# Two heads stacked in the key and query tiles of a sparse attention, and half of the keys made inside the attention loop

## The chip, the cores and the metric

The kernel runs on one core of a Trainium2 chip. TensorE multiplies matrices into PSUM, VectorE (DVE), ScalarE (ACT) and GpSimd (POOL) work on tiles of 128 partitions, SyncE (SP) issues most DMAs. The engines run their own instruction streams and meet through semaphores. The metric is the device time of one execution in microseconds (us); one execution was also recorded by the hardware profiler.

## The reference

One decoder layer over 1024 positions of width 1024, all in float32. What matters here is the sparse attention, 8 heads of width 64 with a shared latent of width 128:

```
c_kv  = rms_norm(a_c, kv_norm_g)                       # (S, 128)
q_lat = einsum('bshd,hdc->bshc', aq, w_uk) * 64**-0.5
# per block of 128 queries, with an indexer's top 256 causal keys selected:
logits = einsum('bthc,btkc->bthk', q_lat, kv_sel)
probs  = softmax(where(valid, logits, -inf))
o_lat  = einsum('bthk,btkc->bthc', probs, kv_sel)
y_dsa  = einsum('bshc,hcd->bshd', o_lat, w_uv)
mix    = concat([y_ret, y_dsa]) @ w_out;   x = x + rms_norm(mix, post_mix_g)
```

A retention branch gives y_ret ahead of it, and a SwiGLU FFN and a gated embedding come behind.

## The kernel before

The kernel keeps float32 accuracy with faster matmuls by splitting an operand into a high part in the type fp32r and a low part (the difference, also fp32r), and adding products of the parts. Instead of absorbing w_uk into the queries it makes keys of width 64 for each head, and instead of the latent output it makes values of width 64.

**Order of the work.** Input projection with the indexer's scores beside it, a bitwise search for the top-256 threshold on VectorE (it runs on beside later stages), retention (4 pairs of heads by 8 chunks), the retention half of the output projection (`retention_mix`, L950), the keys (`head_keys`, L869), the attention loop (L1089 to L1115), the FFN, the embedding. The order on each engine is written out by hand; semaphores count what is done.

**Keys.** For each head h, TensorE multiplies w_uk of the head by the normalised latents CKVT, as plain F32, two halves of 512 positions. WUK holds each head's 64 columns twice, so that the product has the head's key in partitions 0 to 63 and again in 64 to 127. ScalarE writes the scaled high part of all 128 partitions to KEYS_HI[h] (L1413); VectorE writes the low part of one half of the partitions (L2059) to KEYS_LO[h // 2], where two heads lie on top of each other.

**Logits.** Step t of the loop is block b = t // 8 and head h = t % 8; block b has (b + 1) * 128 keys. QST holds, for a head, the high part of the query in the head's 64 partitions and its low part in the other 64. So one matmul of full height with KEYS_HI[h] gives hi x hi + lo x hi. A second one, whose query tile (`query_zeros`, a region of FTRZ, or QZ_LAST) holds the high part and zeros in the other partitions, gives hi x lo with KEYS_LO (L907, L908). The results of successive heads alternate between `pair(0)` and `pair(1)`, two PSUM banks each, so that the logits of head t wait for the mask of head t - 2:

```
if t >= 2:
    pe.wait_ge(s["v_lm"], t - 1)
```

**The rest of a step.** VectorE adds the mask and takes the maximum (`mask_logits`, L2082), ScalarE takes the exponent (L1422), TensorE transposes the probabilities in pieces of 128 columns into `pair(2)` (L916), ScalarE copies them (L1431), and every second step TensorE multiplies two heads' probabilities by the values (L930, 64 output columns a head), every fourth it transposes the reciprocals of the sums into the same bank (L935). `pair(2)` is single: the next transposes wait for the copy. TensorE transposes head t - 2 in step t. The products of the values (`block_values`, L889) stand in steps 0 to 10, in banks 1 and 3. In step b * 8 + 12 the output projection of block b follows (L983, 16 matmul instructions); logits of the next head go ahead of it. Behind it a chain over ScalarE and GpSimd adds the retention half, normalises and makes the rows of the FFN, whose transposes (L993) go through `pair(2)` too, one block later. In the steps from 56 on ScalarE casts FFN rows (L1481) and VectorE makes their low part (L2127) between masks. In steps 8 to 31 VectorE also does nine pieces of the threshold search (`pieces_beside`, L328). `keep_clock` (L717) issues transposes of the identity whose result nobody reads.

**Queries.** ScalarE writes the query's high parts of block b + 1 in step b * 8 + 4 (four casts of 64 x 512, L1399 and L1406), GpSimd the low parts (two, L2638), and GpSimd clears the zero-padded tiles (three memsets, L2621).

Of the kernel before, what the change touches and what calls it, by code (L numbers as in the profile page):

```python
# [29 lines left out]
P = 128  # L30
# [4 lines left out]
H = 8  # L35
# [38 lines left out]
def build(nc, x, p, positions, pre_mix_g, w_in, ret_norm_g, ret_norm_b, kv_norm_g, idx_k_norm_g,  # L74
# [95 lines left out]
    WUK = sb("wuk", [P, H, 2, HD], 112)  # L170
    KEYS_HI = [sb(f"keys_hi{h}", [P, S], a, F32R) for h, a in enumerate((172, 80, 76, 84, 88, 108, 140, 200.5))]
# [7 lines left out]
    QST = [sb(f"qst{i}", [P, H, P], a, F32R) for i, a in enumerate((72, 60))]  # L179
    FTRZ = sb("ftrz", [P, KT, S], 12, F32R)  # L180
    QZ_LAST = sb("qz_last", [P, H, P], 176, F32R)
# [79 lines left out]
    def query_zeros(b):  # L261
        if b == RT - 1:
            return QZ_LAST[:, :, :]
        c = RT - 1 - b % 2
        return FTRZ[:, :, c * P:(c + 1) * P]

# [87 lines left out]
    AHEAD_FROM = H - 1 + OUT_LAG  # L354
# [22 lines left out]
    KEYS_PAIR = (2, 3, 1, 0, 2, 1, 3, 2)  # L377
# [14 lines left out]
    VALUES_AT = {0: 0, 1: 1, 3: 2, 4: 3, 6: 4, 7: 5, 9: 6, 10: 7}  # L392

    def value_bank(j):
        return bank(1 + 2 * (j % 2))
# [97 lines left out]
    def _(sp):  # L493
# [79 lines left out]
        for j in range(2):  # L573
            sp.dma_start(WUK[:, :, j, :], w_uk[0].rearrange("h c d -> c h d")).then_inc(s["load_wuk"], 16)
# [21 lines left out]
        for b in range(RT):  # L596
            if b == RT - 2:
                sp.wait_ge(s["t_lg"], (RT - 1) * H + 2)
# [110 lines left out]
    def _(pe):  # L709
# [159 lines left out]
        def head_keys(h):  # L869
            if h == 0:  # L870
                pe.wait_ge(s["load_wuk"], 16 * 2)
                pe.wait_ge(s["a_nt"], 1)
            if h < 4:
                pe.wait_ge(s["a_m0"], RT // 2 + h + 1)
            else:
                pe.wait_ge(s["v_kl"], 1 + 1 + (0, 2, 1, 4)[h - 4])
            for k0 in range(0, S, 512):
                m = pe.matmul(pair(KEYS_PAIR[h])[:, k0:k0 + 512], WUK[:, h, :, :].rearrange("p j d -> p (j d)"),  # L878
                              CKVT[:, k0 // 512, 0:512], start=True, stop=True)
            m.then_inc(s["t_kb"], 1)  # L880

        def block_values(j):

            if j == 0:
                pe.wait_ge(s["load_wuk"], 16 * 3)
            if j >= 2:
                pe.wait_ge(s["a_vt"], j - 1)
            c = j % 4 * P
            pe.matmul(value_bank(j), CKVT[:, j // 4, c:c + P], WUVR[:, :, :].rearrange("p h d -> p (h d)"),  # L889
                      start=True, stop=True).then_inc(s["t_vt"], 1)  # L890

        def logits(t):
            b, h = divmod(t, H)
            if h == 0:
                pe.wait_ge(s["v_qlo"], KT + 1 + 2 * b)
            if t < 3:
                pe.wait_ge(s["v_kl"], 1 + (4, 6, 8)[t])
            if 2 <= t < H:
                keep_clock(7, 6 if t == 2 else 3)
            if t >= 2:  # L900
                pe.wait_ge(s["v_lm"], t - 1)
            keys = (b + 1) * P
            qz = query_zeros(b)
            for k0 in range(0, keys, 512):
                k1 = min(k0 + 512, keys)
                o = pair(t % 2)[:, k0:k1]
                pe.matmul(o, QST[b % 2][:, h, :], KEYS_HI[h][:, k0:k1], start=True, stop=False)  # L907
                m = pe.matmul(o, qz[:, h, :], KEYS_LO[h // 2][:, k0:k1], start=False, stop=True)  # L908
            m.then_inc(s["t_lg"], 1)
# [108 lines left out]
        for h in range(H):  # L1018
            head_keys(h)
# [199 lines left out]
    def _(act):  # L1219
# [169 lines left out]
        def query_hi(b):  # L1389
# [3 lines left out]
            if b >= 2:  # L1393
                act.wait_ge(s["t_lg"], H * (b - 1))
            q = QST[b % 2][:, :, :].rearrange("p (m h) c -> p m h c", h=2)
            if b >= 1:
                query_hi_alone(b)
# [4 lines left out]
        def query_hi_alone(b):  # L1402
            act.wait_ge(s["p_zero"], 5 if b == 0 else 6 if b < RT - 1 else 7)
            q = query_zeros(b).rearrange("p (m h) c -> p m h c", h=2)
            for h, j in enumerate(HALF):
                sc.copy(q[j, :, h, :], AQ[j, :, b * P:(b + 1) * P])  # L1406

        def head_keys_hi(h):
            act.wait_ge(s["t_kb"], h + 1)
            if h == 0:  # L1410
# [1314 lines left out]
```

## Time and profile before

| | us |
|---|---|
| median of 3 runs (1459.29 to 1460.16) | 1459.33 |
| profiled execution | 1458.91 |
| its span, first to last instruction | 1457.2 |
| TensorE busy in it | 1395.7 (96%) |
| VectorE / ScalarE / GpSimd busy | 992.2 / 632.2 / 333.3 |

A busy share is an average over stages with different limits, so the stage that an edit touches is read by itself: a table of stretches shows what each engine did in it, the timeline shows the order and, in square brackets, how long an engine idled before an instruction and what ended that. The chain of waits follows the work that ended last back to the beginning.

### The profile page before, as it was taken

The page shows a single profiled execution, that of the slowest core. Times are in us where ns is not written, and L with a number is a line of the kernel's source. Part 1 is how long each engine was busy: PE and PEld are TensorE (multiplying, and loading weights), DVE is VectorE, ACT ScalarE, POOL GpSimd, SP SyncE. Part 2 cuts the span into 40 slices and gives each one's busy share as a digit, 9 for nine tenths or more (in the row PEclk, how much of TensorE's full clock was granted, in tenths as well). Part 3 has the DMA queues.
Part 4 walks back from the last instruction along what each step waited for, and adds up shares of the span by engine and source line. Part 5 has one row for each costly group of instructions (what it writes and reads, how often), then busy time and mean ns, then how long its engine had stood idle before and what let it go on. Part 6 is the DMA issues. An engine that isn't in the chain of part 4 may idle for free.

```text
span 1457.2 us, 19106 instructions
## 1 busy us (share of the span) xinstructions
PE 1395.7 (96%) x7001; PEld 1124.9 (77%) x7001; DVE 992.2 (68%) x1555; ACT 632.2 (43%) x1253; POOL 333.3 (23%) x391
## 2 busy tenths in 40 slices
PE   7999999999899888998999999999999999999998
PEld 6887888887776446665778888888887888888886
DVE  5748889998998573342787777777777765556543
ACT  6444543316724767785532222222222555453211
POOL 3545556702620466443000000000000000000000
PEclk9999999999999999999999999999999999999999
DMA  6322233226323012122233444455566967672111
GB/s 211 81 55 82 68 96 114 85 82 219 93 102 130 30 45 86 45 73 87 73 128 127 155 159 158 169 174 173 173 202 223 340 223 239 219 227 89 59 58 44
DMA packets 138142, 189.27 MB, mean 130 GB/s; under 512 B 13760, under 2 KB 76608, under 8 KB 138048
## 3 DMA queue, kind: packets, MB, share of 16 engines
q1 hardware_dynamic: 121216, 152.44, 32.8%
q10 hardware_dynamic: 16832, 35.61, 6.4%
q8 instruction: 56, 0.92, 0.3%
q14 instruction: 38, 0.31, 0.1%
HBM read 130.34 MB, written 57.67 MB: 129 GB/s over the span
## 4 chain that ended last, share of the span: by engine, by line
PE 80%; DVE 6%; ACT 5%; issue 4%; POOL 2%; DMA 1%; DVEq 1%; SPq 0%; ACTq 0%; POOLq 0%
PE ps L712 21%; PE ps L714 21%; PE ps L713 21%; PE ps L983 4%; PE ps L916 2%; PE ps L930 2%; PE ps L753 1%; ACT pt L1431 1%; PE ps L878 1%; ACT lm L1422 1%; DMA raw<-in_w_in 1%; DVE sc L1886 1%; PE ps L907 1%; ACT ftr L1477 1%; PE ps L993 1%
## 5 line engine op out<-in xcount | busy, mean ns | idle before, releaser
L2518 POOL TENSOR_TENSOR smf<-smf,sml 128x1 f32<-128x1 f32 x16 | 9.1, 580 | 741.3 <-DVE smf L2399 627.2
L712 PE MATMUL ps<-bh,ah 128*128 128x512 f32 x308 | 120.1, 390 | 3.0 <-DVE u2b L2252 3.0
L714 PE MATMUL ps<-bh,al 128*128 128x512 f32 x308 | 119.8, 389 | 0.0
L713 PE MATMUL ps<-bl,ah 128*128 128x512 f32 x308 | 119.8, 389 | 0.0
L712 PE MATMUL ps<-wbh,xth 128*128 128x512 f32 (+1 forms) x320 | 119.1, 372 | 0.0
L713 PE MATMUL ps<-wbl,xth 128*128 128x512 f32 (+1 forms) x320 | 118.0, 369 | 0.0
L714 PE MATMUL ps<-wbh,xtl 128*128 128x512 f32 (+1 forms) x320 | 118.0, 369 | 0.0
L2346 DVE TENSOR_TENSOR al<-ra,ah 128x512 fp32r<-128x512 f32 x77 | 53.1, 690 | 72.5 <-ACT ah L1642 72.3
L712 PE MATMUL ps<-th,ssh 128*128 128x512 f32 x240 | 93.6, 390 | 1.8 <-DVE u2b L2228 1.2
L713 PE MATMUL ps<-tl,ssh 128*128 128x512 f32 x240 | 93.4, 389 | 0.0
L714 PE MATMUL ps<-th,ssl 128*128 128x512 f32 x240 | 93.4, 389 | 0.0
L2524 POOL TENSOR_TENSOR wbl<-raw,wbh 128x512 fp32r<-128x512 f32 (+1 forms) x56 | 71.5, 1282 | 88.9 <-ACT wbh L1248 88.7
L1642 ACT CAST ah<-ra 128x512 fp32r<-128x512 f32 x77 | 47.8, 620 | 99.0 <-DMA rb<-down_sums 50.3
L2082 DVE CUSTOM_DVE_ANT_0 lm<-ps,sc 128x384 f32<-128x384 f32 (+5 forms) x48 | 42.5, 889 | 59.9 <-PE ps L916 50.2
L1517 ACT CAST ssh<-ss 128x2048 fp32r<-128x2048 f32 x20 | 38.3, 1914 | 79.3 <-DVE ss L2204 79.3
L712 PEld LDWEIGHTS ps<-bh,ah 128*128 128x128 f32 x308 | 57.8, 188 | 15.2 <-DVE u2b L2252 3.4
L714 PEld LDWEIGHTS ps<-wbh,xtl 128*128 128x128 f32 x320 | 61.0, 191 | 10.2
L712 PEld LDWEIGHTS ps<-wbh,xth 128*128 128x128 f32 x320 | 61.2, 191 | 9.0
L713 PEld LDWEIGHTS ps<-wbl,xth 128*128 128x128 f32 x320 | 61.1, 191 | 8.9
L714 PEld LDWEIGHTS ps<-bh,al 128*128 128x128 f32 x308 | 57.8, 188 | 12.1
L713 PEld LDWEIGHTS ps<-bl,ah 128*128 128x128 f32 x308 | 57.8, 188 | 12.0
L916 PE MATMUL ps<-tab,lm 128*128 128x128 f32 x288 | 45.8, 288 | 20.5 <-ACT pt L1431 15.7
(351 smaller groups left out, 3868.6 us busy)
## 6 DMA issues: line engine op xcount, KB each, us to landing
raw<-in_w_in SPq DMA_DIRECT2D x49, 256.0 KB, 3.1
wt<-in_w_ffn_down SPq DMA_DIRECT2D x44, 256.0 KB, 7.2
down_sums<-wt ACTq DMA_DIRECT2D x44, 256.0 KB, 5.1
ra<-hidden_sums SPq DMA_DIRECT2D x44, 256.0 KB, 3.0
rb<-down_sums SPq DMA_DIRECT2D x44, 256.0 KB, 4.1
raws<-in_w_ffn_gate SPq DMA_DIRECT2D x21, 512.0 KB, 4.1
raws<-in_w_ffn_up SPq DMA_DIRECT2D x21, 512.0 KB, 5.3
ret_rows<-stg SPq DMA_DIRECT2D x32, 320.0 KB, 3.5
```

Of the source, the lines that this page charges most:

```text
L712: pe.matmul(o, ah, wh, start=start, stop=False, skip_group_check=resumes)
L713: pe.matmul(o, ah, wl, start=False, stop=False, skip_group_check=resumes)
L714: return pe.matmul(o, al, wh, start=False, stop=stop, skip_group_check=resumes)
L753: m = pe.matmul(pair(1 + n % 2)[:, k0:k1], QS[:, h, (b - B0) * P:(b - B0 + 1) * P], key[:, k0:k1], start=(key is KH), stop=(key is KL))
L916: m = pe.transpose(pair(2)[:, j * P:(j + 1) * P], LM[t % 3][:, j * P:(j + 1) * P], ID)
L930: ins = pe.matmul(bank(6 + g % 2)[HALF[half], m % 2 * P:(m % 2 + 1) * P], VT[j][:, t % H * HD:(t % H + 1) * HD], PT[t % 3][:, j * P:(j + 1 ...
L983: m = pe.matmul(pair(2)[:, ds], YDT[:, k, :], WO[:, k, ds], start=(k == 0), stop=(k == NP - 1))
L1517: sc.copy(SSH[slot][:, :, :, :], SS[slot][:, :, :, :]).then_inc(s["a_gh"], 1)
L1642: sc.copy(AH[i][:, :], RWA[i][:, :]).then_inc(s["a_dhh"], 1)
L2082: v.tensor_tensor_reduce(LM[t % 3][:, 0:keys], pair(t % 2, keys), mask, -1.0, 3.0e38, ALU.add, ALU.min, cols["nmax"][:, t % 4:t % 4 + 1]). ...
L2346: v.tensor_tensor(lo[i][:, :], raw[i][:, :], hi[i][:, :].bitcast(F32), ALU.subtract)\
L2524: g_.tensor_tensor(WBL[c % 2][:, k, 0:w], RAW[raw_slot(n)][:, 0:w], WBH[c % 2][:, k, 0:w].bitcast(F32), ALU.subtract).then_inc(s["p_wlo"], 1)
```

## The change

- KEYS_HI becomes four tiles with two heads on top of each other, like KEYS_LO; WUK holds each head's columns once, and one product makes the keys of two heads.
- The products of positions 0 to 511 stay ahead of the loop, one for each pair of heads, in banks 4 to 7. Those of positions 512 to 1023 move into steps 7, 10, 13 and 15, in bank 3, with their high part on ScalarE a step later and their low part on VectorE two steps later. (Keys from 512 on are first used by block 4, step 32.)
- Query tiles QHI and QLO hold two heads on top of each other, without zeros; the zero-padded tiles and their memsets go.
- The logits of two heads are issued at once, in even steps: three passes (hi x hi, lo x hi, hi x lo), in each of them a matmul over partitions 0 to 63 into `pair(0)` and one over 64 to 127 into `pair(1)`. They wait for both masks of the pair before. At an output projection the next pair goes behind it.
- The products of the values spread over steps 0 to 22 and use bank 1 alone; two search pieces of a block move from its step 4 to its step 5.

```diff
-    WUK = sb("wuk", [P, H, 2, HD], 112)
-    KEYS_HI = [sb(f"keys_hi{h}", [P, S], a, F32R) for h, a in enumerate((172, 80, 76, 84, 88, 108, 140, 200.5))]
+    WUK = sb("wuk", [P, H, HD], 108)
+    KEYS_HI = [sb(f"keys_hi{m}", [P, S], a, F32R) for m, a in enumerate((80, 172, 76, 84))]
...
-        return 2 if t % H == 4 and t > H + 4 - 1 else int(t in (17, 25, 27))
+        return 2 if t % H == 5 else int(t in (17, 25, 27))
...
-    VALUES_AT = {0: 0, 1: 1, 3: 2, 4: 3, 6: 4, 7: 5, 9: 6, 10: 7}
+    VALUES_AT = {0: 0, 5: 1, 9: 2, 11: 3, 14: 4, 17: 5, 19: 6, 22: 7}
+    KEYS_AT_STEP = {7: 0, 10: 1, 13: 2, 15: 3}
...
-        for j in range(2):
-            sp.dma_start(WUK[:, :, j, :], w_uk[0].rearrange("h c d -> c h d")).then_inc(s["load_wuk"], 16)
+        sp.dma_start(WUK[:, :, :], w_uk[0].rearrange("h c d -> c h d")).then_inc(s["load_wuk"], 16)
...
+        def head_keys(m, half):
...
+            elif half == 1 and m >= 1:
+                pe.wait_ge(s["v_kl"], 1 + keys_at(m - 1, 1))
+            pe.matmul(key_bank(m, half), WUK[:, 2 * m:2 * m + 2, :].rearrange("p h d -> p (h d)"), CKVT[:, half, 0:512],
+                      start=True, stop=True).then_inc(s["t_kb"], 1)
...
+        def pair_logits(u):
+            b, m = divmod(u, NP)
...
+            if u >= 1:
+                pe.wait_ge(s["v_lm"], 2 * u)
+            keys = (b + 1) * P
+            passes = ((QHI[b % 2], KEYS_HI[m]), (QLO[b % 2], KEYS_HI[m]), (QHI[b % 2], KEYS_LO[m]))
+            for k0 in range(0, keys, 512):
+                k1 = min(k0 + 512, keys)
+                for i, (q, k) in enumerate(passes):
+                    for h, j in enumerate(HALF):
+                        ins = pe.matmul(pair(h)[:, k0:k1], q[j, m, :], k[j, k0:k1], start=(i == 0), stop=(i == 2))
+            ins.then_inc(s["t_lg"], 1)
...
-            if t <= AHEAD_FROM:
-                logits(t)
-            elif t + 1 < STEPS and at_block(t, OUT_LAG) is None:
-                logits(t + 1)
+            if t < STEPS and t % 2 == 0 and at_block(t - 2, OUT_LAG) is None:
+                pair_logits(t // 2)
+            if 2 <= t < H:
+                keep_clock(7, 3)
...
+            if t in KEYS_AT_STEP:
+                head_keys(KEYS_AT_STEP[t], 1)
             if at_block(t, OUT_LAG) is not None:
-                if t + 1 < STEPS:
-                    logits(t + 1)
                 out_projection(at_block(t, OUT_LAG), 0)
                 out_projection(at_block(t, OUT_LAG), 1)
+                if t + 2 < STEPS:
+                    pair_logits(t // 2 + 1)
...
-            for h, j in enumerate(HALF):
-                ins = sc.copy(q[j, :, h, :], AQ[j, :, b * P:(b + 1) * P])
-            ins.then_inc(s["a_qhi"], 1)
+            sc.copy(QHI[b % 2][:, :, :], AQ[:, :, b * P:(b + 1) * P]).then_inc(s["a_qhi"], 1)
...
+        def head_keys_lo(m, half):
+            dve.wait_ge(s["a_kh"], 1 + keys_at(m, half))
+            ks = KEY_HALF[half]
+            v.scalar_tensor_tensor(KEYS_LO[m][:, ks], key_bank(m, half), HD ** -0.5, KEYS_HI[m][:, ks].bitcast(F32),
+                                   ALU.mult, ALU.subtract).then_inc(s["v_kl"], 1)
...
-            dve.wait_ge(s["t_lg"], t + 1)
+            dve.wait_ge(s["t_lg"], t // 2 + 1)
```

## Rows read from the trace of the kernel before

**Rows 1.** The page's chain that ended last, by engine.
```profile
PE 80%; DVE 6%; ACT 5%; issue 4%; POOL 2%; DMA 1%; DVEq 1%; SPq 0%; ACTq 0%; POOLq 0%
```

**Rows 2.** Stretches: length, busy (x instructions) by engine, granted clock, DMA share, GB/s.
```profile
471.00:488.60 17.60, 15.74 (x100) 10.59 (x100) 6.05 (x33) 15.53 (x52) 2.54 (x2) 1.00 0.00 0
488.60:510.60 22.00, 16.88 (x94) 9.78 (x93) 14.60 (x31) 14.08 (x38) 15.25 (x9) 1.00 0.14 49
510.60:537.60 27.00, 22.05 (x124) 13.44 (x123) 19.85 (x31) 18.65 (x42) 17.47 (x12) 0.94 0.18 59
...
591.50:621.50 30.00, 28.25 (x214) 20.46 (x213) 9.43 (x20) 22.56 (x40) 16.70 (x13) 1.00 0.16 54
621.50:653.80 32.30, 30.56 (x237) 22.29 (x236) 13.50 (x25) 25.85 (x45) 15.78 (x12) 1.00 0.28 82
```

**Rows 3.** Timeline ahead of the loop: start, us, engine, line, operation [idle before].
```profile
454.73 13.89 PE L878 MATMUL ps<-ckvt,wuk 128*128 128x512 f32 x32
...
456.64 1.02 ACT L1413 ACTIVATE keys_hi<-ps 128x1024 fp32r<-128x1024 f32 x1 [0.70 <-PE ps L878]
...
457.78 1.22 DVE L2059 SCALAR_TENSOR_TENSOR keys_lo<-ps,keys_hi 64x1024 fp32r<-64x1024 f32 x1 [0.76 <-ACT keys_hi L1413]
...
470.98 0.29 DVE L2082 CUSTOM_DVE_ANT_0 lm<-ps,tri 128x128 f32<-128x128 f32 x1
```

**Rows 4.** Timeline of TensorE in the retention stage, one turn of its loop.
```profile
346.50 0.27 PE L808 MATMUL ps<-tab,rp 128*128 128x128 f32 x1
346.61 0.27 PE L809 MATMUL ps<-tab,rp 128*128 128x128 f32 x1
346.72 0.39 PE L816 MATMUL ps<-rp 128*128 128x128 f32 x2
347.03 0.49 PE L827 MATMUL ps<-qkt 64*128 64x128 f32 x4
347.46 0.49 PE L839 MATMUL ps<-rst,qkt 128*128 128x128 f32 x2
347.78 0.61 PE L841 MATMUL ps<-rp,st 128*128 128x128 f32 x4
348.23 0.27 PE L808 MATMUL ps<-tab,rp 128*128 128x128 f32 x1
```

**Rows 5.** Timeline of TensorE, logits of one head of block 7.
```profile
635.64 0.48 PE L907 MATMUL ps<-keys_hi,qst 128*128 128x512 f32 x1
635.96 0.40 PE L908 MATMUL ps<-keys_lo,qz_last 128*128 128x512 f32 x1
...
636.42 0.39 PE L908 MATMUL ps<-keys_lo,qz_last 128*128 128x512 f32 x1
```

**Rows 6.** Timeline of TensorE, two waits in blocks 1 and 2.
```profile
500.76 0.44 PE L916 MATMUL ps<-tab,lm 128*128 128x128 f32 x2 [1.77 <-ACT pt L1431]
...
507.32 0.44 PE L907 MATMUL ps<-keys_hi,qst 128*128 128x384 f32 x1 [1.77 <-DVE sml L2082]
```

**Rows 7.** Timeline of TensorE, transposes of block 5 and what stood before them.
```profile
608.60 1.09 PE L993 MATMUL ps<-tab,fn 128*128 128x128 f32 x8
...
610.79 0.87 PE L916 MATMUL ps<-tab,lm 128*128 128x128 f32 x6 [0.29 <-ACT ftr L1477]
...
617.95 0.98 PE L916 MATMUL ps<-tab,lm 128*128 128x128 f32 x7 [1.00 <-ACT pt L1431]
```

**Rows 8.** Timeline of TensorE and VectorE in the steps from 56 on.
```profile
646.36 0.44 PE L935 MATMUL ps<-tab,ydt 128*128 128x128 f32 x2
...
647.76 0.69 DVE L2127 TENSOR_TENSOR ftl<-ftr,fth 128x512 fp32r<-128x512 f32 x1 [1.47 <-ACT fth L1481]
...
648.37 1.22 DVE L2082 CUSTOM_DVE_ANT_0 lm<-ps,sc 128x1024 f32<-128x1024 f32 x1
```

**Rows 9.** A line's instructions (ns min/median/max), and a row of all waits, 454 to 690.
```profile
L1399 ACT CAST qst<-aq x16: 614/617/622, 420.1 to 621.7; 64x512 fp32r<-64x512 f32 x16
...
ACT mxa L1461 <- PE ps L983: 30.1, 15, 3.8
```

More of the change, by code:

```diff
@@ L353, in build @@
     OUT_LAG = 5
-    AHEAD_FROM = H - 1 + OUT_LAG
     ADD_LAG, SQ_LAG, FN_LAG, FT_LAG = (OUT_LAG + i for i in (2, 3, 4, 5))
@@ L390, in build, with key_bank, keys_at @@
     tp_at = {u: n for n, u in enumerate(tp_use)}
-    VALUES_AT = {0: 0, 1: 1, 3: 2, 4: 3, 6: 4, 7: 5, 9: 6, 10: 7}
-    def value_bank(j):
-        return bank(1 + 2 * (j % 2))
+    VALUES_AT = {0: 0, 5: 1, 9: 2, 11: 3, 14: 4, 17: 5, 19: 6, 22: 7}
+    KEYS_AT_STEP = {7: 0, 10: 1, 13: 2, 15: 3}
+    KEY_HALF = (slice(0, 512), slice(512, S))
+    def key_bank(m, half):
+        return bank(4 + m if half == 0 else 3)
+    def keys_at(m, half):
+        return NP * half + m + 1
     def pairs_done(t):
@@ L867, in tp_free @@
                 pe.wait_ge(s["a_tp"], tp_at[use])
-        def head_keys(h):
-            if h == 0:
+        def head_keys(m, half):
+            if half == 0 and m == 0:
                 pe.wait_ge(s["load_wuk"], 16 * 2)
                 pe.wait_ge(s["a_nt"], 1)
[L873 to L880, printed above, removed]
+                pe.wait_ge(s["a_m0"], RT - 2)
+            elif half == 1 and m >= 1:
+                pe.wait_ge(s["v_kl"], 1 + keys_at(m - 1, 1))
+            pe.matmul(key_bank(m, half), WUK[:, 2 * m:2 * m + 2, :].rearrange("p h d -> p (h d)"), CKVT[:, half, 0:512],
+                      start=True, stop=True).then_inc(s["t_kb"], 1)
@@ L882, in block_values @@
         def block_values(j):
[L884 to L887, printed above, removed]
+            if j >= 1:
+                pe.wait_ge(s["a_vt"], j)
             c = j % 4 * P
-            pe.matmul(value_bank(j), CKVT[:, j // 4, c:c + P], WUVR[:, :, :].rearrange("p h d -> p (h d)"),
+            pe.matmul(bank(1), CKVT[:, j // 4, c:c + P], WUVR[:, :, :].rearrange("p h d -> p (h d)"),
                       start=True, stop=True).then_inc(s["t_vt"], 1)
[L892 to L901, printed above, removed]
+        def pair_logits(u):
+            b, m = divmod(u, NP)
+            if m == 0:
+                pe.wait_ge(s["v_qlo"], KT + 1 + b)
+            if u == 0:
+                pe.wait_ge(s["a_m0"], RT)
+                pe.wait_ge(s["v_kl"], 1 + keys_at(0, 0))
+            elif u == 1:
+                pe.wait_ge(s["v_kl"], 1 + keys_at(NP - 1, 0))
+            elif u == NPAIRS // 2:
+                pe.wait_ge(s["v_kl"], 1 + keys_at(NP - 1, 1))
+            if u >= 1:
+                pe.wait_ge(s["v_lm"], 2 * u)
@@ L1017, in _ @@
             retention_mix(b, range(NP))
-        for h in range(H):
-            head_keys(h)
+        for m in range(NP):
+            head_keys(m, 0)
         def gate_up_half(slot, half, first=False, parts=(0, 1)):
@@ L1393, in query_hi, with head_keys_hi @@
             if b >= 2:
[L1394 to L1397, printed above, removed]
-            for h, j in enumerate(HALF):
-                ins = sc.copy(q[j, :, h, :], AQ[j, :, b * P:(b + 1) * P])
-            ins.then_inc(s["a_qhi"], 1)
[L1402 to L1410, printed above, removed]
+                act.wait_ge(s["t_lg"], NP * (b - 1))
+            sc.copy(QHI[b % 2][:, :, :], AQ[:, :, b * P:(b + 1) * P]).then_inc(s["a_qhi"], 1)
+        def head_keys_hi(m, half):
+            act.wait_ge(s["t_kb"], keys_at(m, half))
+            if half == 0 and m == 0:
                 act.wait_ge(s["t_m0"], RT)
                 act.wait_ge(s["v_y"], NP)
-            sc.mul(KEYS_HI[h][:, :], pair(KEYS_PAIR[h]), HD ** -0.5).then_inc(s["a_kh"], 1)
+            sc.mul(KEYS_HI[m][:, KEY_HALF[half]], key_bank(m, half), HD ** -0.5).then_inc(s["a_kh"], 1)
         def exponent(t):
@@ L1434, in read_values @@
             act.wait_ge(s["t_vt"], j + 1)
-            sc.copy(VT[j][:, :], value_bank(j)).then_inc(s["a_vt"], 1)
+            sc.copy(VT[j][:, :], bank(1)).then_inc(s["a_vt"], 1)
         def spread_roots(g):
@@ L1569, in _ @@
             read_retention_mix(b)
-        for h in range(H):
-            if h == 3:
-                query_hi_alone(0)
-            head_keys_hi(h)
+        for m in range(NP):
+            head_keys_hi(m, 0)
         for t in range(STEPS + TAIL):
@@ L2065, in _ @@
             search_step(SEARCH_B, m, JUNKM)
-        for h in range(H):
-            head_keys_lo(h)
+        for m in range(NP):
+            head_keys_lo(m, 0)
         def mask_logits(t):
```

52 lines of the change are left out of this document (13 added, 39 removed).

## The prediction

> **What bounds the kernel now.** The page's chain of waits comes first: TensorE carries 80% of the path [rows 1], so a stage is worth what its TensorE order is worth. The table by stage comes second. It shows the attention loop, 471 to 684 us, as the one long stretch where TensorE is not full: 15.7 of 17.6, 16.9 of 22.0, 22.1 of 27.0, 28.3 of 30.0 and 30.6 of 32.3 us busy in its successive pieces [rows 2]. Early pieces have 2 to 5 us of idle TensorE each, late pieces under 2. Third is the timeline ahead of the loop [rows 3]: the keys of all eight heads, 32 matmul instructions, run from 454.73 for 13.89 us, and VectorE masks the first logits at 470.98. VectorE's own earlier work ended at 457.02 (its first key part starts at 457.78 after 0.76 idle). So some 12 us here are key making that nothing else covers. Everything after the loop waits for the loop, not for a clock or a load, so a shift of the loop should reach the end whole.
>
> **Keys ahead of the loop.** One F32 512-column instruction takes 13.89/32 = 0.434 us [rows 3]. The change leaves 4 products (8 instructions) ahead: TensorE is done at 454.73 + 3.5 = 458.2. ScalarE is free at 455.94 (it started its first key read at 456.64 after 0.70 idle) and follows TensorE; a read of 1024 columns takes 1.02, of 512 about 0.6 (estimate: half and a fixed part), so the fourth is in SBUF near 459.0. VectorE's low part falls from 1.22 for 1024 columns to about 0.69 for 512 (the 128x512 subtraction in [rows 8]), starts at 457.1 and ends its fourth near 459.8. First mask: 459.9 instead of 470.98, **-11.1 us**. Bounds: 1.22 kept for each low part, starting at 457.1, gives 462.0 (-9.0); low parts hidden altogether gives 458.9 (-12.1).
>
> **The pair's logits.** Before, a head of 1024 keys takes four matmuls: the second starts 0.32 after the first, then one each 0.23 (635.96 to 636.42 is two) [rows 5]. So a head costs 0.32 + 3 x 0.23 = 1.01 and a pair 2.02. After, a pair needs three passes per 512 columns if the two 64-row matmuls share the array. The retention scores show such matmuls: four of them span 0.49 us, exactly as long as the two full-height ones behind them [rows 4]. They do share it: 6 x 0.23 = 1.38. But the same rows show a price. One turn of that loop, from 346.50 to 348.23, takes 1.73 us. It streams 1 + 1 + 2 + 2 + 2 + 4 = 12 steps of 0.11 (346.50 to 346.61 is one; the four 64-row matmuls are two steps), 1.3 us. So 0.4 is lost, and the turn holds one change from full height to 64 rows and one back. I put all of it on the two changes, 0.2 each: the 64-row group takes 0.43 to its follower for what streams in 0.22. Bounds for a pair: 0 (the loss belongs to the weight loads of these short F32 forms) and 0.6. A pair then costs 1.38 + 0.4 = 1.78.
>
> The Trainium skill, TensorEngine Tiling (Array Packing), section Theoretical Speedup, puts the gain at up to 2x for a small dimension of 64 or less; by that alone the pair would cost 1.38. The same page, section Key Properties, says that changing the tiling mode drains TensorE, without a price; by that the 0.4 stays. Rows 4 agree with both.
>
> Over the loop: one pass fewer for 4 pairs x 4608 columns x 0.449 ns (0.23/512) = -8.3 us; the extra 0.09 at the start of a head goes twice per pair, 32 x 0.18 = -5.8; two mode changes per pair, 32 x 0.4 = +12.8. TensorE's logits are worth **-1.3 us** in all, far less than a quarter of them. It is inside the terms below: about -0.24 a pair at 1024 keys, nothing at 512, +0.16 at 128.
>
> **The order of the steps.** I walk the loop from the end of one output projection to the end of the next.
>
> First mask to the first projection: six products of values followed the first mask before, now three of values and two of keys: one less, -0.87. The small blocks pay +0.1 to +0.16 for each of seven pairs, +0.9, and the second pair can only start when both masks of the first are done, +0.6. **+0.6**; bounds -1.5 to +2.
>
> Block 1 takes in three products of values and two of keys, 5 x 0.87 = 4.3. Of these, the two nearest to the projection fall into a gap that exists (1.77 us, transposes waiting for ScalarE, which waits for the row sums on GpSimd [rows 6]). The other three are on the path: **+2.6**. Its other wait, 1.77 on a search piece of VectorE [rows 6], stays: the next pair now waits for two masks behind the piece instead of one. Bounds 0 to +5.
>
> Block 2 takes one product, in the same kind of gap. Its searches now follow odd heads and lie under the projection; I expect the wait of nearly 2 us that a piece makes to go, and 0.7 to come back from a wait described next. **-1.2**; bounds -3 to +1. The granted clock of that piece is 0.94 [rows 2]; if the fall does not recur, the lower end is right.
>
> Blocks 3 to 5: before, every transpose had logits between it and the next, which hid ScalarE's copy, except at the projection step: there 1.00 us is lost [rows 7]. After, the pair's logits hide it there. But the next pair is issued right behind the projection, and so two transposes then stand side by side: 0.9 lost instead of 1.0. And behind the FFN row transposes (608.60) the next transposes came at 610.79, with a head's logits in that gap and 0.29 of idle [rows 7]; now nothing lies in it and about 1.2 is lost. Per block +0.3 to +0.8 from that, against 0 to -0.9 from logits and the small waits between pairs: 0, +0.1, -0.4, **-0.3** together; bounds -6 to +4.
>
> Block 6 meets the **new wait** that I weigh most. In the last eight steps VectorE makes one low row part after each mask, and that waits for ScalarE's cast, which stands behind the read of the normaliser sums: 646.36, 647.76 and 648.37 are the sums' transposes, the low part and the next mask [rows 8]. One head ahead, TensorE could go on with another head. Now the pair of heads 60 and 61 waits for the mask of 59: 648.37 + 1.22 + 0.1 is 3.3 us behind the transposes at 646.36, while TensorE has 1.0 us of other work. 2.3 lost, and 0.4 for the later start of the part before: **+2.7**; bounds 0 to +4. Queued behind it are the last transposes and the projection of block 6.
>
> Tail: the last pair delays the first transposes by 0.5 and the rest is ScalarE's chain: **+0.5**; bounds -1 to +1.
>
> **Costed at nothing.** ScalarE's query casts fall from four of 0.617 to one per block [rows 9]. They stand in the projection step, where ScalarE waits for TensorE anyway, 30.1 us in 15 waits [rows 9]; without that cover the saving would be 1.9 us a block, which only block 0 could use and which I have put into its lower bound. GpSimd's two subtractions become one and three memsets go: its queue waits for those casts. The half-size key weights load earlier than needed. On SP only one load goes and one wait changes its count. Moved key products on their own queues: ScalarE +0.6 and VectorE +0.69 each, four times, beside TensorE's 0.87; behind them the next exponent and mask, which the pair's lead covers.
>
> **Sum.** -11.1 + 0.6 + 2.6 - 1.2 - 0.3 + 2.7 + 0.5 = -6.2. The profiled execution took 1458.91 us (span 1457.2), so 1452.7; the median of the runs is 0.4 higher, 1459.33, so **1453.1, told as 1453.0**.
>
> **Rivals.**
> *Mode changes are cheap.* If a change from transposes costs nothing, 0.4 goes for the 20 pairs of blocks 3 to 7, where TensorE is nearly full: -8, and with a little from block 2 about 1444. For it: rows 4 are one place, with other shapes. Against it: the loss is there on both sides of that group. The speedup section named above would give this time.
>
> *The gain is given back.* Two masks before each pair, on a VectorE that is busy 19.9 of 27 us in block 2 [rows 2], cost another 3 to 6 us, or the moved products find no gap: 1456.4 to 1462. For it: three of my terms are new waits. Against it: late pieces use VectorE 9.4 of 30 us [rows 2].
>
> *The two heads do not run at once.* 3 further passes for each pair: 3 x 4 x 4608 x 0.449 ns = +24.8 on TensorE, of which 20 on the path of the fuller blocks: 1473, **slower than before**. It decides from the point where a quarter (6.2/24.8) of the second head's streaming is not overlapped. For it: the shape here is fp32r and the trace has 64-row matmuls only in F32. Against it: rows 4.
>
> **How the numbers follow.** My case 0.50 (1448 to 1456.4), cheap mode changes 0.28 (below 1448), given back 0.14, not at once 0.08. A measurement of this kernel tells about 0.2% from no change, 2.9 us: faster 0.78, same 0.14, slower 0.08. Front bounds of 9.0 to 12.1 and the waits' bounds reach 1443 and 1459; about two in ten are left out.
>
> **What would show it.** Right: first mask near 460; two logits matmuls starting together, 0.23 per pass; 0.2 us between transposes and logits; first projection some 10.5 us earlier, the second 8, the last 5 to 8; a wait of TensorE for VectorE near the end of block 6. Wrong: logits matmuls 0.23 apart one by one; the first projection less than 8 us earlier; no wait in block 6; or a loop that gets shorter block by block.

## The result, and the profile after

The changed kernel took 1450.39 us (median of 4 runs, 1449.32 to 1452.05) against 1459.74 for the kernel before (4 runs): ratio 0.9942, interval 0.9928 to 0.9956. The forecast was 1453.0. (Run again beside other runs of the kernel before, it took 1453.36, ratio 0.9957; the experiments show where the two differ.) The profiled execution took 1449.32 us, its span 1447.6, which is 9.6 less than before; the prediction's steps said 6.2 less.

The page's chain by engine, after:

```profile
PE 56%; DVE 3%; issue 3%; ACT 3%; DMA 1%; POOL 0%; SPq 0%; ACTq 0%; DVEq 0%; POOLq 0%
```

These shares add up to only 66% (those of [rows 1] to 99%), so this chain was followed back over less of the span, and its 56% can't be set beside 80%. What compares is the busy time: TensorE's fell from 1395.7 to 1385.3 us, by 10.4, a little more than the span, and stays at 96%.

The stretches after, cut as in [rows 2] from one output projection to the next (length, busy time and instructions by engine, granted clock, DMA share, GB/s):

```profile
459.40:475.40 16.00, 15.48 (x108) 8.97 (x107) 6.57 (x33) 13.04 (x47) 1.27 (x1) 1.00 0.37 143
475.40:500.30 24.90, 22.37 (x112) 11.15 (x110) 13.53 (x35) 14.02 (x39) 12.58 (x8) 0.93 0.12 43
500.30:524.90 24.60, 20.83 (x136) 11.96 (x134) 18.91 (x29) 16.25 (x39) 16.75 (x11) 1.00 0.19 65
...
578.50:608.10 29.60, 27.25 (x229) 19.10 (x227) 9.39 (x20) 20.30 (x37) 14.45 (x11) 1.00 0.16 54
608.10:642.10 34.00, 29.79 (x255) 21.02 (x252) 11.98 (x22) 24.18 (x41) 14.50 (x11) 1.00 0.27 79
```

The reader is to see three things. The piece up to the first projection has 0.5 us of idle TensorE where [rows 2] had 1.9. The next piece is longer than before and holds a stretch at the lower of the two clock levels (1.2 instead of 2.4 GHz). The piece of block 6, the last shown, has 4.2 us of idle TensorE instead of 1.7.

Ahead of the loop, in the timeline that answers to [rows 3]:

```profile
454.57 3.59 PE L871 MATMUL ps<-ckvt,wuk 128*128 128x512 f32 x8
...
455.67 0.60 ACT L1397 ACTIVATE keys_hi<-ps 128x512 fp32r<-128x512 f32 x1
...
456.39 1.42 DVE L2041 SCALAR_TENSOR_TENSOR keys_lo<-ps,keys_hi 128x512 fp32r<-128x512 f32 x2 [1.50 <-ACT keys_hi L1397]
...
458.83 0.69 DVE L2041 SCALAR_TENSOR_TENSOR keys_lo<-ps,keys_hi 128x512 fp32r<-128x512 f32 x1 [0.17 <-ACT keys_hi L1397]
459.44 0.28 DVE L2064 CUSTOM_DVE_ANT_0 lm<-ps,tri 128x128 f32<-128x128 f32 x1
```

The first mask starts at 459.44 where it started at 470.98: 11.5 us of key making are gone from in front of the loop.

One pair of 1024 keys, which answers to [rows 5] (TensorE's timeline, a row groups the two heads' matmuls as x2):

```profile
621.77 0.98 PE L909 MATMUL ps<-tab,lm 128*128 128x128 f32 x7
622.69 0.50 PE L901 MATMUL ps<-keys_hi,qhi 64*128 64x512 f32 x2
623.02 0.40 PE L901 MATMUL ps<-keys_hi,qlo 64*128 64x512 f32 x2
...
623.95 0.39 PE L901 MATMUL ps<-keys_lo,qhi 64*128 64x512 f32 x2
624.27 0.98 PE L909 MATMUL ps<-tab,lm 128*128 128x128 f32 x7
```

A pass is 0.23 us for two heads, six of them 1.38; from the end of the last transpose before (621.77 + 7 x 0.11 = 622.54) to the first one behind is 1.73. So 0.35 go beyond the streaming (forecast 1.78 and 0.4).

The waits of TensorE that the change brought, from its timeline (in brackets the idle time and what ended it):

```profile
489.37 2.08 PE L871 MATMUL ps<-ckvt,wuk 128*128 128x512 f32 x2 [1.38 <-DVE keys_lo L2041]
...
598.21 0.88 PE L909 MATMUL ps<-tab,lm 128*128 128x128 f32 x6 [1.10 <-ACT ftr L1461]
...
637.55 0.50 PE L901 MATMUL ps<-keys_hi,qhi 64*128 64x512 f32 x2 [1.98 <-DVE sml L2064]
...
1115.84 0.50 PE L707 MATMUL ps<-bh,ah 128*128 128x512 f32 x1 [3.76 <-DVE u2b L2234]
```

The first is the last key product, which waits for the bank that the product before it used. The second and third were forecast (1.2 and 2.3). The last lies 440 us behind the loop, at the turn from the FFN's up products to its down products; it was 2.98 before.

### The profile page after: what moved, and what is told of

Read it like the earlier page. It is cut to its first block, busy times and chain, and to the rows that moved or that the text cites. A ratio compares the mean times of both kernels' runs of the same rounds, so it can differ in the third digit from the quotient of the medians.

```text
span 1447.6 us, 19218 instructions
## 1 busy us (share of the span) xinstructions
PE 1385.3 (96%) x7078; PEld 1112.9 (77%) x7078; DVE 979.7 (68%) x1554; ACT 612.6 (42%) x1229; POOL 322.1 (22%) x381
## 4 chain that ended last, share of the span: by engine, by line
PE 56%; DVE 3%; issue 3%; ACT 3%; DMA 1%; POOL 0%; SPq 0%; ACTq 0%; DVEq 0%; POOLq 0%
PE ps L707 15%; PE ps L709 15%; PE ps L708 15%; PE ps L976 3%; PE ps L909 2%; PE ps L923 2%; PE ps L901 2%; ACT pt L1415 1%; ACT ftr L1461 1%; PE ps L1164 0%; PE ps L986 0%; ACT lm L1406 0%; DVE tl L2167 0%; DMA rb<-in_w_ffn_down 0%; DVE wt L2322 0%
## 5 line engine op out<-in xcount | busy, mean ns | idle before, releaser
L709 PEld LDWEIGHTS ps<-bh,al 128*128 128x128 f32 x308 | 57.8, 188 | 12.1
```

The source lines that it names most:

```text
L709: return pe.matmul(o, al, wh, start=False, stop=stop, skip_group_check=resumes)
```

## The experiments

Each run below is the changed kernel with one edit. The starts of the eight output projections cut its trace into the same pieces, so an edit's effect is read in its own piece, and the ratio to the kernel before says what reached the end. Kernels that ran together share their runs of the kernel before: the first four rows 1459.52 us (11 runs), the next four 1458.39 (15 runs), the last two 1457.19 (9 runs). Block 1 is the piece from the first to the second projection, and so on; block 7 is the one to the last.

| kernel | median us (runs) | ratio to before, interval | first, second, last projection |
|---|---|---|---|
| changed, again | 1453.36 (6) | 0.9957, 0.9943 to 0.9972 | 475.47, 501.64, 675.89 |
| e1_key16 | 1453.20 (5) | 0.9959, 0.9947 to 0.9971 | 475.38, 499.64, 672.34 |
| e2_rows | 1447.72 (6) | 0.9922, 0.9907 to 0.9936 | 475.48, 499.54, 669.49 |
| e3_both | 1449.33 (6) | 0.9939, 0.9925 to 0.9952 | 475.41, 499.69, 670.85 |
| e4_ahead | 1450.99 (5) | 0.9950, 0.9937 to 0.9964 | 476.87, 498.10, 672.10 |
| e5_headmajor | 1450.40 (2) | 0.9950, 0.9932 to 0.9968 | 475.37, 500.23, 672.99 |
| e7_values | 1461.64 (5) | 1.0033, 1.0021 to 1.0046 | 484.88, 508.96, 682.23 |
| e8_casts | 1455.50 (11) | 0.9984, 0.9968 to 1.0000 | 477.64, 501.75, 677.15 |
| e9_rows_ahead | 1447.75 (5) | 0.9926, 0.9912 to 0.9939 | 478.99, 500.21, 671.25 |
| e10_rows_again | 1449.15 (5) | 0.9943, 0.9930 to 0.9955 | 475.29, 501.48, 672.66 |

**The changed kernel again.**

> The changed kernel itself, as the measure for the runs beside it. All theories: about 1450 us; projections of the loop starting near 475.4, 500.3, 524.9, 550.8, 578.5, 608.1, 642.1 and 672.9 us, with TensorE waiting 1.38 us for VectorE's low key part before the last moved key product, a clock fall right there, and 1.98 us for a mask before the pair of heads 60 and 61.

The median came 3 us above what was expected. Its profile has a span of 1452.2, 4.6 more than the first, with the same instructions. Up to the first projection the two agree within 0.1 us. Block 1 is 1.30 longer, block 6 1.55, and all other pieces of the loop agree within 0.03; another 1.7 came behind the loop, where the clock fell too. Block 1 in it:

```profile
475.50:501.60 26.10, 23.58 (x111) 11.79 (x109) 13.52 (x34) 14.03 (x39) 12.55 (x8) 0.87 0.12 41
```

The clock is 0.87 where the first profile had 0.93: twice as long at 1.2 GHz behind the wait of 1.38. In block 6 the passes behind the wait of 1.98 are 0.43 apart instead of 0.23:

```profile
638.99 0.74 PE L901 MATMUL ps<-keys_hi,qhi 64*128 64x512 f32 x2 [1.98 <-DVE sml L2064]
639.52 0.63 PE L901 MATMUL ps<-keys_hi,qlo 64*128 64x512 f32 x2
639.95 0.63 PE L901 MATMUL ps<-keys_lo,qhi 64*128 64x512 f32 x2
```

So one kernel differs from execution to execution by whether the clock falls behind its waits, and such a difference can be as large as an edit's effect.

**The last key product one step later.**

```diff
-    KEYS_AT_STEP = {7: 0, 10: 1, 13: 2, 15: 3}
+    KEYS_AT_STEP = {7: 0, 10: 1, 13: 2, 16: 3}
```

> The last of the four moved key products goes from step 15 to step 16; nothing else. Theory A (the wait of 1.38 us for the low part of the product before, and the 3.4 us at half clock that begin in it, are a cost of the placement): the distance from the first projection to the second falls from 24.9 to about 22.3 us, the clock doesn't fall in block 1, and the total is 2 to 3 us lower than the changed kernel's. Rival B (block 1 is paced by the row chain over ScalarE and GpSimd, and the idle merely moves): the distance stays above 24 us and the total within 1 us.

The wait of 1.38 is gone, block 1 took 24.26 instead of 24.87 at a clock of 1.00, and the time did not move, as rival B had it. A new wait stands at the end of the block:

```profile
497.63 0.44 PE L901 MATMUL ps<-keys_hi,qhi 64*128 64x384 f32 x2 [2.02 <-DVE sml L2064]
```

The next kernel, which leaves block 1 as it was and in whose profile the clock held there, took 24.06 with the wait of 1.38 in it. So by itself the wait costs nothing (later waits take it up); the fall behind it does, 0.8 us in the first profile and 2.1 in the second. In the seven profiles whose key products and values stand as in the changed kernel the clock fell there in five (not in e2 and e8); in the four with the last product moved (e1, e3, e4, e9) in none.

**Row parts two at a time.** VectorE's low row parts of the last eight steps stand behind every second mask, so that none stands between the two masks of a pair.

```diff
-            if STEPS - H <= t < STEPS:
+            if STEPS - H <= t < STEPS and t % 2 == 1:
+                rows_lo(0, t - 1 - (STEPS - H))
                 rows_lo(0, t - (STEPS - H))
```

> In the last eight steps VectorE makes its two low row parts of a pair of steps after the second mask instead of one after each mask. Theory A (a pair's logits wait for a mask that stands behind a low row part): the wait of 1.98 us before heads 60 and 61 goes, the distance from the sixth projection to the seventh falls from 33.9 to about 32 us, and the total is 1.5 to 2 us lower. Rival B (the tail is ScalarE's chain anyway, or the low parts become late for the FFN): the seventh projection is earlier, but the last one and the total move by less than 0.7 us.

VectorE's timeline in the changed kernel:

```profile
632.45 1.22 DVE L2064 CUSTOM_DVE_ANT_0 lm<-ps,sc 128x1024 f32<-128x1024 f32 x1
...
635.66 0.69 DVE L2109 TENSOR_TENSOR ftl<-ftr,fth 128x512 fp32r<-128x512 f32 x1 [1.98 <-ACT fth L1465]
636.27 1.22 DVE L2064 CUSTOM_DVE_ANT_0 lm<-ps,sc 128x1024 f32<-128x1024 f32 x1
```

and with the edit:

```profile
631.75 1.22 DVE L2064 CUSTOM_DVE_ANT_0 lm<-ps,sc 128x1024 f32<-128x1024 f32 x1
...
632.89 1.22 DVE L2064 CUSTOM_DVE_ANT_0 lm<-ps,sc 128x1024 f32<-128x1024 f32 x1
```

Two masks of one pair were 3.82 us apart, because the row part between them waited for ScalarE's cast; now they are 1.14 apart. The wait of 1.98 is gone and block 6 took 32.50 instead of 33.91. This is the mechanism that the prediction gave for its new wait. The time came 5.6 us below the changed kernel run again, where 1.5 to 2 were expected. At the last projection this profile is 3.4 ahead of the first: 1.4 from block 6, 0.8 from block 1, where the clock held, and 1.3 from block 7.

**Both edits.**

> Both edits of the two runs before together. Theory A: the effects add, 3.5 to 5 us below the changed kernel, about 1446 us. Rival B: what the first gives is given back before the second acts, or the second before the end; not more than 2 us below.

The time is 4.0 us below the changed kernel run again, as theory A had it, but 1.6 above e2_rows, so the two gains did not add. Block 6 took 32.52, as in e2; block 7 took 30.75, with a fall of the clock behind a wait of 1.74, where e2, with the same wait and no fall, had 29.56. (Without the row parts' edit that block took 30.86 to 30.88 in the first profile, c0, e1, e5 and e8.) So 1.4 us in block 6 are the edit's, and what it gives in block 7 hangs on the clock.

**All keys ahead of the loop.**

```diff
-    KEYS_AT_STEP = {7: 0, 10: 1, 13: 2, 15: 3}
+    KEYS_AT_STEP = {}
...
-        return bank(4 + m if half == 0 else 3)
+        return bank(4 + m)
...
-        for m in range(NP):
-            head_keys(m, 0)
+        for half in range(2):
+            for m in range(NP):
+                head_keys(m, half)
```

(the same two loops for the high and low parts on ScalarE and VectorE)

> All eight half products of the stacked keys are made ahead of the loop again, in banks 4 to 7 twice; none stands in the steps. It undoes the moving and keeps the stacking and the logits of two heads. Theory A (ahead of the loop nothing covers a product, in the steps half of it is covered): first mask 3.3 to 3.6 us later, near 463; first projection 1.5 to 1.9 us later than 475.4, since two products leave the steps before it; second projection 2 to 3 us earlier than 500.3, since two products and the wait for the last of them leave block 1. So the total ends 2 to 3 us below the changed kernel's. Rival B (the gain ahead of the loop is the moving's own and lasts): the total is 1.5 to 3.5 us above.

```profile
453.99 7.03 PE L871 MATMUL ps<-ckvt,wuk 128*128 128x512 f32 x16
```

The first mask started at 462.29 instead of 459.44, 2.9 later, and the products themselves had started 0.6 earlier than in the first profile (453.99, not 454.57). Counted from their start, the first mask comes after 8.3 us instead of 4.9: the four products cost 3.4 in front, as theory A had it. Of that, 1.4 came back by the first projection, where two products fewer stand, and block 1 took 21.23, 3.64 less than in the first profile and 2.8 less than in e2_rows, where the clock held too. Counted from the first key product, the second projection comes after 44.1 us instead of 44.9 in e2_rows; a stretch at the lower clock in block 7, which took 32.18 instead of 30.86, took back more than that. Neither theory's total came: 0.9950 lies between the two ratios of the changed kernel. So moving the second half of the keys into the loop, a part of the change, gains nothing: the 3.4 that it saves in front it pays in blocks 0 and 1.

**The three passes of one head, then of the other.**

```diff
-                for i, (q, k) in enumerate(passes):
-                    for h, j in enumerate(HALF):
+                for h, j in enumerate(HALF):
+                    for i, (q, k) in enumerate(passes):
```

> The six matmuls of a pair's 512 columns in another order: three passes of the one head, then three of the other, instead of the heads by turns. Same work, same mode. Theory A (two 64-row matmuls overlap only with a neighbour of the other half of the array): five steps of 0.23 instead of three per 512 columns, so a full pair of block 7 takes 2.6 instead of 1.7 us, TensorE gets 16.5 us more over the loop, and the total is 10 to 15 us higher. Rival B (TensorE looks ahead past matmuls of its own half): starts stay in pairs and the total within 1 us.

```profile
592.34 0.51 PE L901 MATMUL ps<-keys_hi,qhi 64*128 64x512 f32 x2
592.67 0.41 PE L901 MATMUL ps<-keys_hi,qlo 64*128 64x512 f32 x2
592.90 0.40 PE L901 MATMUL ps<-keys_lo,qhi 64*128 64x512 f32 x2
```

Nothing changed: every projection within 0.1 us of the first profile. In the program three matmuls of head 0 stand ahead of head 1's first, yet the trace shows two first passes together, the second 10 ns behind the first (3 in the changed kernel, where the program has them side by side), and so on through the pair. A record does not name its head; that the second is head 1's follows from the program, where the only other one with these tiles and 512 columns stands fourth. The theory that the order in the program decides which heads overlap falls. The Trainium skill, TensorEngine Tiling (Array Packing), section Key Properties, says that tiles operate independently and that different tiles can execute weight loads and matmuls in parallel. This trace agrees.

**The price of a mode change.** In the four pairs of block 3 a transpose of full height, whose result nobody reads, stands behind the first and the second pass.

```diff
+                    if b == 3 and i < 2:
+                        keep_clock(3, 1)
```

> In the four pairs of block 3, one full-height transpose of 128 columns (of the identity, into an unused bank) stands behind the first and behind the second pass. Theory A (a change between full height and 64 rows costs about 0.2 us each way): each insertion lengthens the pair by 0.11 + 0.4 = 0.5 us, so the first pass to the third is about 1.5 us apart instead of 0.57. Rival B (no cost of the change; only the transpose and the load of its weights): 0.11 to 0.22 per insertion, first pass to third under 1.05.

The same pair without (changed kernel) and with:

```profile
531.95 0.50 PE L901 MATMUL ps<-keys_hi,qhi 64*128 64x512 f32 x2
532.28 0.40 PE L901 MATMUL ps<-keys_hi,qlo 64*128 64x512 f32 x2
532.52 0.39 PE L901 MATMUL ps<-keys_lo,qhi 64*128 64x512 f32 x2
532.84 0.66 PE L909 MATMUL ps<-tab,lm 128*128 128x128 f32 x4
```

```profile
533.35 0.51 PE L901 MATMUL ps<-keys_hi,qhi 64*128 64x512 f32 x2
533.78 0.33 PE L715 MATMUL ps<-tab 128*128 128x128 f32 x1
534.04 0.51 PE L901 MATMUL ps<-keys_hi,qlo 64*128 64x512 f32 x2
...
535.17 0.66 PE L911 MATMUL ps<-tab,lm 128*128 128x128 f32 x4
```

0.89 became 1.82: 0.465 for each inserted transpose, which itself streams 0.11 as in [rows 4]. So a change to full height and back costs 0.35 here; theory A had 0.4. That any inserted operation with weights of its own costs this does not hold in block 0 of the kernel before, where the same kind of transpose stands among logits of full height:

```profile
471.77 0.28 PE L908 MATMUL ps<-keys_lo,ftrz 128*128 128x128 f32 x1
471.88 0.30 PE L916 MATMUL ps<-tab,lm 128*128 128x128 f32 x1
472.02 0.49 PE L720 MATMUL ps<-tab 128*128 128x128 f32 x3
```

There the starts are 0.11 to 0.14 apart for 128 columns each, so a change of operation within one height adds less than 0.1. TensorE's extra 4 x 0.93 = 3.7 us lengthened the loop by 1.55 in the pieces of these pairs; the rest lay in waits. One run took 1454.89, beside 1458.46 for the kernel before.

**The values back in steps 0 to 10,** in bank 1 alone as the change has it.

```diff
-    VALUES_AT = {0: 0, 5: 1, 9: 2, 11: 3, 14: 4, 17: 5, 19: 6, 22: 7}
+    VALUES_AT = {0: 0, 1: 1, 3: 2, 4: 3, 6: 4, 7: 5, 9: 6, 10: 7}
```

> The products of the values go back to steps 0 to 10, all in bank 1; the rest is the changed kernel. Theory A (spreading them took three products off the way to the first projection and filled gaps behind it): first projection 2 to 3 us later than 475.4; of that 1 to 2 us come back in blocks 1 and 2; total 0.5 to 1.5 us above. Rival B (in the first steps ScalarE sets the pace, and its reads of the values cost as much as TensorE's products): first projection 3 to 5 us later, total 2 us above or more.

Much dearer than either theory had it: the first projection came 9.5 us later, and all later pieces are as before within 1. TensorE's timeline ahead of it has six rows of this kind, 3.3 us in all:

```profile
460.83 1.75 PE L879 MATMUL ps<-wuvr,ckvt 128*128 128x512 f32 x2 [1.43 <-ACT vt L1419]
...
473.85 1.13 PE L879 MATMUL ps<-wuvr,ckvt 128*128 128x512 f32 x2 [0.84 <-ACT vt L1419]
```

With one bank, each product waits until ScalarE has copied the one before. The waits, four products more in front of the projection (3.5 us at 0.87) and a stretch at the lower clock behind the first wait (up to 1.7) make 8.5 of the 9.5. So the wider spacing of the values is not shown to be an extra gain of the change: it is what a single bank for them needs. No run here gives them two banks in the changed kernel.

**Four casts of queries instead of one,** from block 1 on (the first two into a tile that nobody reads).

```diff
-            sc.copy(QHI[b % 2][:, :, :], AQ[:, :, b * P:(b + 1) * P]).then_inc(s["a_qhi"], 1)
+            for q in (SCRQ, QHI[b % 2]):
+                for j in HALF:
+                    ins = sc.copy(q[j, :, :], AQ[j, :, b * P:(b + 1) * P])
+            ins.then_inc(s["a_qhi"], 1)
```

> ScalarE makes four query casts of 64 x 512 per block again from block 1 on; two of them go to a place that nobody reads. Theory A (they stand beside the output projection, where ScalarE waits for TensorE): the loop loses up to 2 us ahead of the first projection, where there is no projection at step 4 to hide them, and nothing behind it; total 0 to 1.5 us above. Rival B (ScalarE's relief is what made the later blocks shorter): 0.5 us or more in each block, total 3 us above or more.

The time rose to 0.9984 of before, 4.5 and 5.1 us above e4 and e5, which share its runs of the kernel before. That is rival B's size, but not its places. From first mask to first projection it took 16.81 instead of 15.94, and block 3 took 28.55 instead of 25.92. The other blocks agree within 0.1 or, in block 1, are shorter because the clock held. Its timeline over the engines shows the places:

```profile
464.66 1.24 ACT L1396 CAST scrq<-aq 64x512 fp32r<-64x512 f32 x2
465.91 1.25 ACT L1396 CAST qhi<-aq 64x512 fp32r<-64x512 f32 x2
...
467.88 0.33 PE L910 MATMUL ps<-tab,lm 128*128 128x128 f32 x1 [0.64 <-ACT pt L1422]
...
528.76 2.27 POOL L2622 TENSOR_TENSOR qlo<-aq,qhi 128x512 fp32r<-128x512 f32 x1 [6.56 <-ACT qhi L1396]
...
537.77 1.06 ACT L1458 ACTIVATE jb<-mxs 128x1024 uint8<-128x1024 f32 x1 [1.77 <-POOL mxs L2634]
...
540.15 0.66 PE L910 MATMUL ps<-tab,lm 128*128 128x128 f32 x4 [2.35 <-ACT pt L1422]
```

In block 0 the transposes wait for a copy that stands behind the casts on ScalarE. In block 3 the wait was 1.27 in the changed kernel; the casts reach it through GpSimd. Its low part of the queries starts 3.5 us later (528.76 instead of 525.30, of which 1.6 is the shift of the loop), the sum behind it later too, ScalarE waits for that sum 1.77 instead of 0.69, and its next copy with it. The lower clock followed (some 1.5 us of the 2.6). The kernel before, with its four casts, had no such delay: that block took 25.94 there. The rest lies in front of the loop and in the down products, at the lower clock, and no run here shows that the casts cause it.

**The row parts and the keys ahead, together, and the row parts again.**

> Both edits: row parts two at a time in odd steps, and all eight half products of the keys ahead of the loop. Theory: the two stretches are apart, so the gains add. Second projection near 498.1 (as with the keys ahead alone), block 6 about 32.5 long and block 7 about 29.6 (as with the row parts alone), last projection 669.5 - 1.4 = 668.1, and 1.4 us less than the row parts alone in the same call: ratio to before 0.991. Rival: the loop's gain does not reach the end, because TensorE's wait for VectorE in the down stage and the half clock behind it grow with it: last projection at 668.1 too, but the time within 0.7 us of the row parts alone.

> The row parts two at a time, once more, as the neighbour of the kernel with both edits: 0.992 of before, as in the first run (0.9907 to 0.9936), last projection near 669.5. Rival: the first run's distance from the changed kernel came from where the half clock fell, and this one comes out at 0.994 to 0.996.

Together they are 1.40 us below the row parts alone, as the sum has it, and the last projection is 1.41 earlier. But the intervals of the two overlap, and the agreement is partly chance: the second projection came at 500.21 instead of 498.1, because a lower clock ahead of the loop (0.83 in 405 to 425 us, 0.91 in e4) made the start late, and its neighbour lost as much at a lower clock in block 1. The row parts alone came out at 0.9943, as the rival said: part of the first run's lead was the clock, and 1.4 us in block 6 are the edit's (32.50, 32.52, 32.52 and 32.52 in four profiles). The version with both has 1447.75 us beside 1457.19 before; that it is better than the row parts alone is not shown, whose first run has as low a ratio (0.9922).

## Why the prediction was right, and where its terms were off

The sign and, in the main, the mechanism were right; the time was 2.6 us lower than forecast. The signs that the prediction named came for the first mask (459.44), the pass of 0.23 and the wait in block 6. The projections came earlier than it said: the first by 13.2 us (it said 10.5), the second by 10.3 (8), the last by 10.8 (5 to 8). So the loop gained 4.6 more than the sum, and 1.2 of that were lost behind it. That the changed kernel run again came out 6.2 below the kernel before, just the sum, is chance: its profile has stretches at the lower clock that the sum does not have. Differences of the two profiles, piece by piece:

| piece | forecast | measured | bounds |
|---|---|---|---|
| front, to the first mask | -11.1 | -11.5 | -12.1 to -9.0 |
| to the first projection | +0.6 | -1.7 | -1.5 to +2 |
| block 1 | +2.6 | +2.9 | 0 to +5 |
| block 2 | -1.2 | -2.4 | -3 to +1 |
| blocks 3 to 5 | -0.3 | -0.6 | -6 to +4 |
| block 6 | +2.7 | +1.6 | 0 to +4 |
| tail (block 7) | +0.5 | +1.0 | -1 to +1 |
| behind the loop | 0 | +1.2 | none given |

**The mis-sized term is the one to the first projection.** It came out at -1.7, outside its bounds and with the other sign. Its pieces were one product fewer (-0.87), the small pairs (+0.9) and the second pair's wait for two masks (+0.6; the row of 460.08 has 0.39). TensorE's busy time in the piece fell by 0.30, from 15.72 to 15.42. That is the product, three `keep_clock` transposes fewer (18 instead of 21, an estimate of 0.33 from the 0.11 of [rows 4], which the sum does not have), and +0.9 for the rest, as forecast. Missing was the idle time that went: 1.88 us of TensorE in this piece before, 0.52 after. The largest part of it is in the trace of before, between ScalarE and TensorE:

```profile
475.38 1.25 ACT L1406 CAST ftrz<-aq 64x512 fp32r<-64x512 f32 x2
476.64 1.25 ACT L1399 CAST qst<-aq 64x512 fp32r<-64x512 f32 x2
...
478.61 0.33 PE L916 MATMUL ps<-tab,lm 128*128 128x128 f32 x1 [1.34 <-ACT pt L1431]
```

The copy that the transposes waited for stood behind four casts, 2.5 us, in step 4 of block 0. The prediction wrote that only block 0 could use the three casts that go, and put them into its lower bound instead of its sum. With the casts back (e8_casts) 0.87 of the gain is gone. The casts were "costed at nothing" because of a cover, ScalarE's 30.1 us of waiting in the projection step [rows 9]; block 0 has no projection ahead of it, and in block 3 the cover hides ScalarE's own time but not GpSimd's chain behind the casts.

**Front.** Right step by step: the products took 3.59 (forecast 3.5), a half read 0.60, a half low part 0.69; VectorE started its first low part at 456.39 rather than 457.1. But e4_ahead shows that 3.4 of the 11.5 are only moved into the loop, where they cost as much or more.

**Pair logits.** Right: two heads run at once, and the two changes of mode cost 0.35 a pair where 0.4 was taken from [rows 4]; e6_switch measured it apart. So the rival of cheap mode changes is wrong in its premise. Nor did the heads run one after the other. The Trainium skill, TensorEngine Tiling (Array Packing), section Theoretical Speedup, says up to twice for a small dimension of 64 or less. A pass of two heads took 0.23 where two full-height matmuls take 0.46 [rows 5], so streaming reached the full factor and the change of mode took part of it back.

**Block 1.** The size was right, its make-up was not: e4_ahead and e2_rows, both at full clock, differ by 2.8 for the two key products and what they wait for. The forecast had no wait for the single bank and no lower clock; without the latter the block is +2.1 (24.06 in e2_rows), so the near hit is partly luck. The wait on a search piece that was to stay takes up the one for the bank: they are 0.67 and 1.38 in e2_rows, and 2.02 and none in e1_key16.

**Block 2.** What exceeds the forecast goes with the clock, 1.00 instead of the 0.94 of [rows 2], which the lower bound named. The wait of a search piece, which was to go, did not: it was 1.46 in this block (at 532.02 in the trace of before; the two of 1.77 in [rows 6] lie in block 1) and is 1.13 at the same place after (522.38).

**Block 6.** The new wait came where it was said (1.98 instead of 2.3) and for the reason given: without the row part between the masks it is gone.

**Behind the loop.** "A shift of the loop should reach the end whole" was wrong by 1.2 us. In all twelve profiles of the changed kernel and its variants the time behind the last projection is longer than before, by 0.6 to 3.8. At the turn to the down products TensorE waits for VectorE, whose row parts wait for a cast of ScalarE, and that for a load. Before and after:

```profile
1116.31 0.62 ACT L1642 CAST ah<-ra 128x512 fp32r<-128x512 f32 x1 [7.67 <-DMA rb<-in_w_ffn_down]
1116.96 0.69 DVE L2346 TENSOR_TENSOR al<-ra,ah 128x512 fp32r<-128x512 f32 x1 [1.70 <-ACT ah L1642]
...
1106.51 0.62 ACT L1626 CAST ah<-ra 128x512 fp32r<-128x512 f32 x1 [8.61 <-DMA rb<-in_w_ffn_down]
1107.16 0.69 DVE L2330 TENSOR_TENSOR al<-ra,ah 128x512 fp32r<-128x512 f32 x1 [2.63 <-ACT ah L1626]
```

In the twelve profiles TensorE's wait is 2.7 to 4.0 us, and in all thirteen, the kernel before included, it is 1.0 to 1.2 longer than VectorE's waits for these casts. So the load sets its length: it took 6.8 us from issue to landing in the first profile, 5.6 before. The prediction had said that everything behind the loop waits for the loop, not for a clock or a load; it waits for both, since the clock fell behind this wait in ten of the twelve. Why the load takes longer is open.

**Given back.** This rival lost, but its mechanism is there: blocks 1 and 6, the tail and the stage behind the loop took 6.6 us from a gain of 16.2.

## What to carry to other kernels

A piece of work that a busy engine no longer does is worth what waits behind it at each place: look for it in the first turn of a loop, where the cover of later turns does not exist yet, and follow it through the engine that is fed by it. Before work is moved from in front of a loop into it, try it where it was: here the move by itself was worth nothing, and the gain in front came from making two heads' keys in one product. Where two results are waited for together, put no other engine's wait between them, and judge edits of 1 us or so piece by piece, because the clock behind a wait can move the total by more.

## What was not expected of the hardware

- Matmuls of 64 rows in the two halves of the array start out of the program's order: with three of one head ahead of three of the other, both heads' first passes started 10 ns apart (e5_headmajor).
- A change between 64 rows and full height and back cost 0.35 us in these fp32r passes, on top of the streaming (e6_switch).
- Behind waits of TensorE of 1.4 to 4 us the granted clock fell to the lower level in some executions of the same kernel and not in others. In block 1 that cost 0.8 or 2.1 us; in block 7 of the changed kernel it cost nothing (30.86 us with it, 30.88 without it in e1_key16), because two later waits took it up (one of 1.74 fell to 1.13, one of 1.00 went). Such stretches lie in all three places where two profiles of the changed kernel differ by 4.6 us together.
